# A deeper software pipeline in the second attention, and two loads with other start conditions

### What is the reference?

```python
def masked_softmax(s, mask):
    s = jnp.where(mask, s.astype(jnp.float32), -jnp.inf)
    m = jnp.max(s, axis=-1, keepdims=True)
    e = jnp.exp(s - m)
    return e / jnp.maximum(jnp.sum(e, axis=-1, keepdims=True), jnp.float32(1e-30))
# nsa_mixer, 8 heads: compressed (15 keys), selected and window keys, with q and k rotated
o = g[..., 0:1] * o_c + g[..., 1:2] * o_s + g[..., 2:3] * o_w
# moba_mixer, 8 heads: causal softmax over all keys of the block
o = jnp.concatenate([o_n, o_m], axis=-1) @ w_o[l]
```

### Which lines change?

One unit more of lookahead in the second attention, and two loads.

In the second attention scores are issued three units ahead of the turn in place of two, and mask, maximum and exponential two units ahead of the normalising in place of one. The small buffers for maxima, negated maxima, sums and reciprocals go from two to three; the three `pr` buffers and their wait stay as they are. Apart from that, the load of the constants (`cst`) starts when the input's rows have arrived in place of the input's columns, and the load of the memory's columns gets a further wait, on the use of the third weight unit of `mix_out`.

```diff
-        mx = [sm(4), sm(4)]; nm = [sm(4), sm(4)]; sme = [sm(4), sm(4)]; rc = [sm(4), sm(4)]
+        mx, nm, sme, rc = ([sm(4) for _ in range(3)] for _ in range(4))
...
# TensorE
-            scores(0)
-            scores(1)
+            for i in range(3):
+                scores(i)
             for i, u in enumerate(us):
-                if i + 2 < len(us):
-                    scores(i + 2)
+                if i + 3 < len(us):
+                    scores(i + 3)
                 pe.wait_ge(*N(nm_, "n", i + 1))
...
# ScalarE (bias and sums now nm[i % 3], sme[i % 3])
             exps(0)
+            exps(1)
             for i, u in enumerate(us):
-                if i + 1 < len(us):
-                    exps(i + 1)
+                if i + 2 < len(us):
+                    exps(i + 2)
                 act.wait_ge(*N(nm_, "t", i + 1))
...
# VectorE (mx, nm, sme, rc now [i % 3])
             mask_max(0)
+            mask_max(1)
             for i, u in enumerate(us):
-                if i + 1 < len(us):
-                    mask_max(i + 1)
+                if i + 2 < len(us):
+                    mask_max(i + 2)
                 normalise(i)
                 if i >= 2:
                     lower(i - 2)
...
# SyncE
-            sp.dma_start(x[:, :, :], A["x"][0].rearrange("(h p) d -> p h d", p=P)).then_inc(S("rows_in"), 16)
+            sp.dma_start(x[:, :, :], A["x"][0].rearrange("(h p) d -> p h d", p=P)).then_inc(S("tab_in"), 16)
...
# GpSimd
-            for k in range(4):
-                g.wait_ge(S(f"x_in{k}"), 16)
+            g.wait_ge(S("tab_in"), 32)
             g.dma_start(cst[:, :], A["const"]).then_inc(S("cst_in"), 16)
...
             g.dma_start(memt[:, :, :], A["mem"].rearrange("b (h p) d -> p (b h) d", p=P)).then_inc(S("mem_in"), 16)
+            g.wait_ge(S("unit_used"), 2 * (PH["mix_out"].unit0 + 3) + CREDIT)
             g.dma_start(columns_in[1][:, :, :], A["mem_columns"]).then_inc(S("mem_in"), 16)
```

More of the change, by code:

```diff
@@ L658, in exps @@
                     a = u["pr"][:, h, 0:u["L"]]
-                    m = nc.scalar.activation(a, a, ACT.Exp, bias=nm[i % 2][:, h:h + 1], scale=u["scale"],
-                                             accum_out=sme[i % 2][:, h:h + 1])
+                    m = nc.scalar.activation(a, a, ACT.Exp, bias=nm[i % 3][:, h:h + 1], scale=u["scale"],
+                                             accum_out=sme[i % 3][:, h:h + 1])
                 m.then_inc(N(nm_, "e")[0], 1)
@@ L707, in mask_max @@
                     link(nc.vector.tensor_tensor(pr[:, :, L - P:L], ps[:, :, L - P:L], rows(C("causal"), 4), ALU.add))
-                link(nc.vector.tensor_reduce(mx[i % 2], pr[:, :, 0:L], AX.X, ALU.max))
-                nc.vector.tensor_scalar(nm[i % 2], mx[i % 2], -u["scale"], None, ALU.mult).then_inc(N(nm_, "m")[0], 1)
+                link(nc.vector.tensor_reduce(mx[i % 3], pr[:, :, 0:L], AX.X, ALU.max))
+                nc.vector.tensor_scalar(nm[i % 3], mx[i % 3], -u["scale"], None, ALU.mult).then_inc(N(nm_, "m")[0], 1)
             def normalise(i):
@@ L714, in normalise @@
                 dve.wait_ge(*N(nm_, "e", i + 1))
-                r = rc[i % 2]
-                link(nc.vector.tensor_scalar(sme[i % 2], sme[i % 2], 1e-30, None, ALU.max))
-                link(nc.vector.reciprocal(r, sme[i % 2]))
+                r = rc[i % 3]
+                link(nc.vector.tensor_scalar(sme[i % 3], sme[i % 3], 1e-30, None, ALU.max))
+                link(nc.vector.reciprocal(r, sme[i % 3]))
                 if u["coef"] is not None:
@@ L1549, in raw_square @@
                 if s == 0:
-                    act.wait_ge(S("tab_in"), 16)
-                    act.wait_ge(S("rows_in"), 16)
+                    act.wait_ge(S("tab_in"), 32)
                 elif s == 1:
@@ L2150, in _ @@
                     todo[at + s - 1] = [lambda it, g=g, s=s: conv(g, s)]
-            phase(PH["wi0"], {}, head={3: [lambda it: (raw_lower(0, 6), raw_lower(0, 7))], 5: [lambda it: (dve.wait_ge(S("tab_in"), 16), raw_mean(0), raw_scale(0))]})
+            phase(PH["wi0"], {}, head={3: [lambda it: (raw_lower(0, 6), raw_lower(0, 7))], 5: [lambda it: (dve.wait_ge(S("tab_in"), 32), raw_mean(0), raw_scale(0))]})
             for k in range(1, 5):
```

### Where does the old version spend its time?

How to read it: one execution, slowest core, us unless ns; L and a number is a source line. 1 busy time by engine, 2 the same in 40 slices (tenths; PEclk the granted TensorE clock), 3 DMA queues, 4 the chain that set the end, 5 groups by cost and what they waited for, 6 DMA issues and landing times.

```text
span 2748.8 us, 35837 instructions
## 1 busy us (share of the span) xinstructions
PE 2685.4 (98%) x13834; PEld 2286.4 (83%) x13834; DVE 1767.5 (64%) x2030; ACT 1322.3 (48%) x1683; POOL 166.7 (6%) x137
## 2 busy tenths in 40 slices
PE   8999999999999999999999999998989999999998
PEld 8999878888888888888888799877878888887887
DVE  4477588776577888665555564657775746645455
ACT  5555454444445454434544544455555344354443
POOL 0002700000000000000000002730000000000000
PEclk9999999999999999999999999999999999999999
DMA  8554089887487868775555566641756867755653
GB/s 316 165 167 138 16 307 308 283 276 266 146 281 250 306 244 310 252 248 190 175 198 199 172 201 200 214 138 39 269 163 199 289 193 253 251 184 183 188 187 130
DMA packets 293175, 583.57 MB, mean 212 GB/s; under 512 B 9328, under 2 KB 46224, under 8 KB 291760
## 3 DMA queue, kind: packets, MB, share of 16 engines
q1 hardware_dynamic: 291056, 568.05, 61.6%
q0 software_dynamic: 1264, 10.49, 0.9%
q10 hardware_dynamic: 720, 3.15, 0.3%
HBM read 579.55 MB, written 2.10 MB: 212 GB/s over the span
## 4 chain that ended last, share of the span: by engine, by line
PE 93%; DVE 2%; DMA 1%; ACT 1%; POOL 1%; issue 1%; SPq 0%; DVEq 0%; ACTq 0%
PE GP L1049 29%; PE GP L1051 28%; PE GP L1050 28%; PE TA L1002 2%; PE TB L1002 1%; DMA raw<-in_w_in 1%; PE TB L625 1%; PE TB L444 1%; DMA raw<-in_w_mix_out 1%; PE GP L419 1%; DVE wlo L2007 0%; POOL flat L912 0%; DVE x L2458 0%; POOL t L912 0%; PE TA L1466 0%
## 5 line engine op out<-in xcount | busy, mean ns | idle before, releaser
L2007 DVE TENSOR_TENSOR wlo<-raw,whi 128x1024 fp32r<-128x1024 f32 (+2 forms) x904 | 1091.4, 1221 | 809.5 <-ACT whi L1509 800.1
L1509 ACT CAST whi<-raw 128x1024 fp32r<-128x1024 f32 (+2 forms) x904 | 926.5, 1032 | 1165.9 <-PE GP L1051 1092.5
L1049 PE MATMUL GP<-whi,hhi 128*128 128x512 f32 (+2 forms) x1792 | 689.0, 385 | 14.8 <-DVE wlo L2007 13.4
L1051 PE MATMUL GP<-whi,hlo 128*128 128x512 f32 (+2 forms) x1792 | 681.0, 380 | 0.0
L1050 PE MATMUL GP<-wlo,hhi 128*128 128x512 f32 (+2 forms) x1792 | 681.0, 380 | 0.0
L1049 PEld LDWEIGHTS GP<-whi,hhi 128*128 128x128 f32 x1792 | 338.4, 189 | 67.8 <-issue 14.5
L1051 PEld LDWEIGHTS GP<-whi,hlo 128*128 128x128 f32 x1792 | 338.1, 189 | 51.9
L1050 PEld LDWEIGHTS GP<-wlo,hhi 128*128 128x128 f32 x1792 | 338.3, 189 | 50.7 <-issue 1.0
L1049 PE MATMUL GP<-whi,bhi 128*128 128x512 f32 x704 | 276.7, 393 | 0.2 <-DVE blo L2068 0.2
L1995 DVE SCALAR_TENSOR_TENSOR ada_acc<-raw,csig,ada_acc 128x512 f32<-128x512 f32 x360 | 270.2, 751 | 10.2
L1051 PE MATMUL GP<-whi,blo 128*128 128x512 f32 x704 | 274.4, 390 | 0.0
(11 more groups left out here) (450 smaller groups left out, 2469.6 us busy)
## 6 DMA issues: line engine op xcount, KB each, us to landing
raw<-in_w_up SPq DMA_DIRECT2D x108, 1024.0 KB, 5.3
raw<-in_w_down SPq DMA_DIRECT2D x108, 1024.0 KB, 5.2
raw<-in_w_ada SPq DMA_DIRECT2D x96, 1024.0 KB, 5.1
raw<-in_w_gate SPq DMA_DIRECT2D x44, 1024.0 KB, 5.3
raw<-in_w_in SPq DMA_DIRECT2D x48, 856.0 KB, 4.7
raw<-in_w_xkv SPq DMA_DIRECT2D x32, 1024.0 KB, 5.7
raw<-in_w_in SPq DMA_DIRECT2D x24, 1024.0 KB, 5.0
raw<-in_w_in SPq DMA_DIRECT2D x24, 864.0 KB, 4.7
```

What stands on the lines that cost most here:

```text
L1049: pe.matmul(o, ahi[:, kt, t], whi[r][:, k, 0:q.width], start=first, stop=False)
L1051: m = pe.matmul(o, alo[:, kt, t], whi[r][:, k, 0:q.width], start=False, stop=last)
L1509: nc.scalar.copy(whi[(2 * g + s) % NRING][:, :, 0:q.width], raw[j % NSLOT][:, 2 * s:2 * s + 2, 0:q.width])\
L2007: TTo(wlo[r][:, :, 0:q.width], raw[j % NSLOT][:, 2 * s:2 * s + 2, 0:q.width], whi[r][:, :, 0:q.width].bitcast(F32), ALU.subtract).then_inc ...
```

### What were the times without the change?

| | before |
|---|---|
| median of three runs | 2752.96 us |
| the profiled execution, its own time | 2750.59 us |
| its span in the trace | 2748.8 us |
| granted TensorE clock, mean share of full speed | 0.993 |
| TensorE busy | 2685.4 us (98%) |
| VectorE busy | 1767.5 us (64%) |
| ScalarE busy | 1322.3 us (48%) |
| GpSimd busy | 166.7 us (6%) |
| TensorE's share of the chain of waits that ended last | 93% |

### What was predicted before the run?

VectorE was taken to set the pace in most of the second attention. The kernel before at 2753 us plus 9 us of new VectorE waits for turns, with nothing gained from the loads, gave 2762 us, range 2755 to 2768 us.

### Did it help?

New time over old: 1.0067, so slower.

| | before | after |
|---|---|---|
| median of 8 runs | 2751.54 us | 2771.02 us |
| the profiled execution, its own time | 2750.59 us | 2768.25 us |
| its span in the trace | 2748.8 us | 2766.5 us |
| granted TensorE clock, mean share | 0.993 | 0.989 |
| TensorE busy | 2685.4 us | 2694.9 us |

The ratio of after to before is 1.0067, with a 95% interval of 1.0056 to 1.0078. The kernel is slower by 19.5 us; a loss of 9 was forecast.

What follows compares the result with a forecast made beforehand.

Steps and rivals of the forecast that it cites:

- The ring: Second attention: VectorE's maximum must wait for the turn between normalisings; ten to twelve rounds grow 0.6 to 1.2 us, 9 us later.
- The clock: Second attention: no term for it; rounds were priced with the old timeline's durations, 3.84 us for a group's values on TensorE.
- The wait for the split of a group: Second attention: VectorE's wait of 2.29 us for a group's split stays, as it hangs on the values.
- The strongest way to the other side: Second attention: VectorE does maxima during split waits, TensorE's work hides the turn wait; four waits of about 2 us go, 2745 us.
- The loads: Constants leave at about 28 us instead of 17.88, needed near 48; the memory columns' new wait is already met; nothing gained.

### Why was the prediction wrong?

The measured loss is 19.5 us. It has two causes of about equal size: VectorE's new waits for a turn, which were forecast, and a slower clock of TensorE in the second attention, mean 0.84 in place of 0.98, which was not. Trials with a fourth buffer for the probabilities (so that the maximum need not wait for the turn just before it) and with fillers (extra turns that nobody uses, in TensorE's gaps) separate them. All four kernels of the table have the deeper lookahead; the second number is the mean granted clock of the stage:

| | three probability buffers | four |
|---|---|---|
| gaps of TensorE left empty | 2771.0 us, 0.84 (the change) | 2760.7 us, 0.84 |
| gaps filled with unused turns | 2759.0 us, 0.96 | 2751.2 us, 1.00 |

The kernel before takes 2751.1 to 2751.5 us. The number of fillers differs, 128 with three buffers and 81 with four.

**The ring, forecast at 9 us: right in its mechanism and near in size.** The ring is the cycle of turn (TensorE), maximum and normalising (VectorE) and the next turn. The prediction said that the maximum of unit i+2, which writes one of only three probability buffers, must wait for the turn of unit i-1, so that VectorE cannot go straight from one normalising to the next. The trace shows it: VectorE waits twelve times for turns in the stage, 12.3 us in all, where it had waited for none. Without fillers a fourth buffer gives back 10.3 us, at a clock of 0.84 with and without it. With fillers it takes the kernel from 2759.0 to 2751.2 us, 7.8 us, a little of which may still be clock (0.96 against 1.00). So the ring costs some 8 to 10 us. Putting the same coupling alone into the kernel before cost 11.5 us, part of that again through the clock, 0.86 in the stage.

**The clock, not in the sum at all: this is the step that failed.** The prediction went through the 16 units "with the durations of the timeline" of before, 3.84 us for the values of a group among them. That held TensorE's durations fixed while it added gaps to its work, and so put the cost of a slower clock at nothing. With the change the granted clock fell to between 0.53 and 0.84 in six of the stage's nine windows of 10 us, where it had been 1.00 in five of seven; TensorE ran for long stretches at 1.2 and not at 2.4 GHz. Its busy time in the stage rose by 11.5 us for the same matmuls, 9.8 of them in the values products, which took 25.9 us in place of 16.1. The runs show that this lengthened the kernel and was not hidden: the fillers took the changed kernel from 2771.0 to 2759.0 us, and with four buffers from 2760.7 to 2751.2 us, 9.5 us, while they moved the kernel before by only 2.3 us. What should have warned was in the trace of before, where the clock from 1888 to 1898 us was 0.83. Behind a gap of 2.42 us the eight turns that take 1.09 us elsewhere took 1.69:

```profile
1888.66 1.69 PE L1002 MATMUL TA<-cst,pr2c 128*128 128x128 f32 x8 [2.42 <-DVE pr2c L725]
```

Of the 19.8 us between 2771.0 and 2751.2, fillers first and then the buffer account for 12.0 and 7.8 us, the buffer first and then fillers for 10.3 and 9.5 us. Some 2.5 us belong to both and can be given to neither alone.

**The wait for the split of a group, said to stay at 2.29 us: wrong in size.** The one that took 2.29 us grew to 5.79; the total went from 11.7 to 23.1 us. It hangs on the values products, as was said, but not on them alone: with a fourth buffer and fillers they took 16.1 us, as before, and the wait was still 17.0 us in all. At the first group VectorE reached the wait 17.5 us after the start of the stage there and before the change, but the split could run only at 20.7 in place of 19.7 us: the deeper order moves the turns and the values back a little by itself.

**The strongest way to the other side, that VectorE would use the split's wait for maxima: did not occur.** Even with the ring cut and the clock held, the deeper lookahead stands at 2751.2 us, against 2748.8 us for the old lookahead with fillers, and VectorE's wait for the split is longer there, 17.0 against 11.7 us. VectorE's fixed order puts the split of a group ahead of the next maximum in both, so the wait itself stays empty, and the first turn comes later: 7.9 us after the start of the stage after the change (1844.83 - 1836.91) against 6.8 us before (1846.18 - 1839.36).

**The loads, said to give nothing: right as far as the times tell.** With them put back the kernel took 2771.6 us, against 2771.0 us. The constants left at 25.30 us, not at the 28 that were estimated, and no wait of TensorE for them shows. The memory's columns left 0.76 us behind `memt`, as before, so their new wait was met already.

What is open: what exactly makes the clock fall. The coupling alone in the old order lowers it (0.86 in the stage), and so does the deeper order with the coupling cut by a fourth buffer (0.84). In the latter TensorE waited before turns for VectorE 12.5 us in the stage, less than the 13.9 us before the change, and still ran at 0.65 to 0.84 where the kernel before ran at 0.88 to 1.00. The sum of these gaps does not decide it, and no run separated their places and lengths.

### What carries over to other kernels?

Before lookahead is deepened, count every buffer that the moved step writes: the lookahead is only as deep as the shortest ring, and moving an operation ahead in an engine's fixed order without a buffer for it turns slack into a closed cycle through another engine. When a change adds gaps to TensorE in a stage that waits already, don't take its durations from the profile before as fixed; price the matmuls on the path a second time at the lower clock, as the other end of the range. The mean clock of the whole kernel makes such a loss look small (0.989 against 0.993, where the stage had 0.84 against 0.98); look at the stage and at windows in it, and fill the gaps with unused matmuls in a trial to see how much of the loss is the clock.

### What did the runs show of the hardware?

Unused work made a kernel faster: 128 extra turns of 128x128 took 12.0 us off. TensorE's clock fell although no gap of it in the stage was longer than 3.01 us in the changed kernel, while gaps of up to 3.08 us before the change left it at 1.00 for most of the stage. In the changed kernel the fall began behind two gaps of 0.77 and 1.45 us with only short scores of 15 keys between them:

```profile
1842.31 1.06 PE L602 MATMUL GP<-flat,qT 128*128 128x15 f32 x8 [0.77 <-DVE small L710]
1844.83 0.72 PE L1004 MATMUL TA<-cst,p 128*15 128x128 f32 x4 [1.45 <-DVE p L726]
1845.34 1.91 PE L1004 MATMUL TB<-cst,p 128*128 128x128 f32 x8
```

In the last row eight turns take 1.91 us, which took 1.04 us before. But these gaps do not decide it. The kernel with the same attention and the loads as before had the same two gaps at the same place, its eight turns behind them took 1.04 us, and the window from 1840 to 1850 us was at 1.00; its clock fell some 10 us later, at a gap of 1.98 us:

```profile
1843.46 1.06 PE L602 MATMUL GP<-flat,qT 128*128 128x15 f32 x8 [0.77 <-DVE small L710]
1845.97 0.61 PE L1004 MATMUL TA<-cst,p 128*15 128x128 f32 x4 [1.45 <-DVE p L726]
1846.42 1.04 PE L1004 MATMUL TB<-cst,p 128*128 128x128 f32 x8
...
1855.72 1.03 PE L1004 MATMUL TA<-cst,p 128*15 128x128 f32 x4 [1.98 <-DVE p L726]
```

Its time was the same, 2771.6 us. So the place of the first fall differed between these two executions, and the time did not.

The Trainium skill, page "TensorE: Matmul & The Clock Gate", section "A second HAM failure mode: psum-queue depth-cycling", tells of a kernel in which brief idle times between groups of matmuls made the clock go back and forth between its two levels and cost throughput. The idle times there go with the cycling of accumulation banks, here they are waits for VectorE; the pattern is the same, and this trace agrees with it, with windows between 0.53 and 1.00 and 9.8 us of longer values products. The same page, section "What's actually happening", says that the slow state is the default and that activity releases it; that fits the trial in which activity alone, of no use, brought the clock back to 1.00 in seven of nine windows of the stage, and in all of them together with the fourth buffer.
